# A hybrid encoder layer with a mixture of experts on one core: extra expert buffers, a split gather, the first norm by quarters, and gates with tokens on partitions

**Profile.** The page is one execution under the profiler, slowest core; times in us unless marked ns, Lnnn a source line. Parts: engine busy times, 40 slices in busy tenths (PEclk is TensorE's granted clock), DMA queues, the critical chain, the costliest instruction groups (busy, mean ns, idle before and its releaser), DMA issues.

```text
span 1685.3 us, 22795 instructions
## 1 busy us (share of the span) xinstructions
PE 1545.0 (92%) x9466; PEld 919.3 (55%) x9466; DVE 693.5 (41%) x842; ACT 391.9 (23%) x422; POOL 197.3 (12%) x129
## 2 busy tenths in 40 slices
PE   5999899898999999979999998988988988989886
PEld 4977679888989998863333422422323323224221
DVE  6768988899997465430121011101201110111111
ACT  4446455563224534320010000000100100100000
POOL 0466550002763000000000000000000000000000
PEclk9999999999999999979999999999999999999998
DMA  8593337434675665769999999999999999999996
GB/s 297 193 223 104 123 126 181 138 108 151 188 185 169 211 219 195 272 247 402 427 426 427 427 427 428 427 428 428 427 428 427 427 428 427 428 427 428 427 427 267
DMA packets 157327, 528.49 MB, mean 314 GB/s; under 512 B 43952, under 2 KB 54576, under 8 KB 107456
## 3 DMA queue, kind: packets, MB, share of 16 engines
q1 hardware_dynamic: 157248, 527.37, 80.5%
HBM read 522.09 MB, written 5.18 MB: 313 GB/s over the span
## 4 chain that ended last, share of the span: by engine, by line
PE 63%; DMA 25%; DVE 7%; ACT 3%; issue 1%; SPq 1%; DVEq 0%; ACTq 0%
DMA buf<-in_w 25%; PE acc L828 14%; PE acc L548 10%; PE acc L550 9%; PE acc L549 9%; PE acc L822 8%; PE mis L782 3%; PE acc L798 3%; DVE wlo L1127 2%; PE mis L689 1%; ACT whi L892 1%; PE mis L636 1%; SPq L500 1%; PE acc L782 1%; ACT sc L965 1%
## 5 line engine op out<-in xcount | busy, mean ns | idle before, releaser
L828 PE MATMUL acc<-buf,gT 128*64 128x512 f32 x2048 | 475.4, 600 | 41.7 <-DMA buf<-in_w 40.6
L828 PEld LDWEIGHTS acc<-buf,gT 128*64 128x64 f32 x2048 | 132.8, 136 | 369.1 <-issue 240.7
L1127 DVE TENSOR_TENSOR wlo<-raw,whi 128x2048 fp32r<-128x2048 f32 x100 | 240.1, 2401 | 129.6 <-ACT whi L892 127.8
L892 ACT ACTIVATE whi<-raw 128x2048 fp32r<-128x2048 f32 x100 | 192.0, 1920 | 312.8 <-PE acc L550 308.0
L822 PE MATMUL acc<-buf,hT 128*64 128x512 f32 x1024 | 235.1, 602 | 25.6 <-DMA buf<-in_w 15.8
L548 PE MATMUL acc<-xh,whi 128*128 128x256 f32 x640 | 186.0, 291 | 11.2 <-DVE wlo L1127 11.2
L549 PE MATMUL acc<-xl,whi 128*128 128x256 f32 x640 | 183.3, 286 | 0.0
L550 PE MATMUL acc<-xh,wlo 128*128 128x256 f32 x640 | 183.1, 286 | 0.0
L822 PEld LDWEIGHTS acc<-buf,hT 128*64 128x64 f32 x1024 | 70.3, 137 | 169.6 <-issue 126.0
L1466 DVE TENSOR_TENSOR hid<-sgm,acc 128x512 f32<-128x512 f32 x16 | 11.0, 688 | 340.2 <-PE acc L828 340.2
L1445 DVE TENSOR_TENSOR xo<-acc,xo 128x1024 f32<-128x1024 f32 x64 | 78.4, 1225 | 149.9 <-PE acc L798 149.9
(11 more groups left out here) (273 smaller groups left out, 1874.2 us busy)
## 6 DMA issues: line engine op xcount, KB each, us to landing
buf<-in_w SPq DMA_DIRECT2D x384, 1024.0 KB, 26.3
raw<-in_w_in SPq DMA_DIRECT2D x64, 1024.0 KB, 5.3
raw<-in_w_out SPq DMA_DIRECT2D x16, 1024.0 KB, 5.0
raw<-in_w_attn_up SPq DMA_DIRECT2D x8, 1024.0 KB, 5.6
raw<-in_w_ssm_up SPq DMA_DIRECT2D x8, 1024.0 KB, 5.1
Tm<-lag_scratch SPq DMA_DIRECT2D x64, 64.0 KB, 4.3
raw<-in_w_glu SPq DMA_DIRECT2D x4, 1024.0 KB, 5.2
x<-in_x SPq DMA_DIRECT2D x2, 1024.0 KB, 6.7
```

The lines of the kernel that those rows point to most:

```text
L828: ins = mm(acc[64 * h:64 * h + 64, int(w == "w3")], gT[:, 2 * k + i, SLOTS * e2:SLOTS * e2 + SLOTS], b[:, 1024 * i + 512 * h:1024 * i + 51 ...
L892: a(whi[:, n % SPL], raw[:, n % RAW], ACT.Copy).then_inc(hi_ready, 1)
L1127: tt_(wlo[:, n % SPL], raw[:, n % RAW], whi[:, n % SPL].bitcast(F32), ALU.subtract).then_inc(lo_ready, 1)
```

**Starting point.**

| what | before |
|---|---|
| median of 3 runs | 1686.45 us (1685.53 to 1686.97) |
| profiled execution | 1687.11 us, span 1685.3 us |
| mean granted TensorE clock | 0.983 |
| TensorE matmul busy | 1545.0 us, 92% |
| VectorE / ScalarE / GpSimd busy | 693.5 / 391.9 / 197.3 us |
| DMA | 528.49 MB, mean 314 GB/s |
| chain that ended last | PE 63%, DMA 25%, DVE 7%, ACT 3% |

**Reference program.**

```python
def layer(x):
    xn = rmsnorm(x, norm1)
    h  = xn @ w_in                       # columns q | k | v | u | gate_A | gate_B, 8192 of them
    A  = diff_attention(q, k, v)         # 8 heads, QK norms, two softmax maps each, head norm
    B  = s5_bidirectional(u)             # 64 groups of 16 channels, scans both ways, GELU, sigmoid GLU
    m  = sigmoid(gate_A) * (A @ w_attn_up) + sigmoid(gate_B) * (B @ w_ssm_up)
    x  = x + m @ w_out
    return x + hier_moe(rmsnorm(x, norm2))

def hier_moe(xn, ...):                   # top-1 of 4 groups, then top-2 of 4 experts in it
    for e in range(16):
        hid = silu(t @ w1[e]) * (t @ w3[e])      # w1, w3: 2048 x 1024
        out += combine[:, e:e + 1] * (hid @ w2[e])   # w2: 1024 x 2048
```

**Change tried.**

- Experts: four of the first pair's units (16 to 19) get buffers of their own, `extra`, which are used once, and the ring of 16 goes on behind them. The first gather is split: quarters 0 and 1 ahead of the first unit, quarters 2 and 3 behind units 1 and 3, and a unit waits for its own quarter only. The copy of `xn` to `xo` moves behind unit 19. The last expert's w2 is loaded by halves of the columns, so that the first half's two scatters and adds stand before the last units, and the stores follow the halves.
- First norm: scaling, transposes and the split into halves go by quarters of the features, and the gain of the norm is applied per partition after the transposes; the broadcast load of the gain (1 MB) and many small loads of parameters are replaced by a few, and two of them come three units later.
- Gates: GA, GB, AT and SS (48 units) are laid out "tok"; the merged result is then transposed, 32 transposes of 128x128.
- The squares of the QK norms are taken at other units, with one reciprocal root for all; the squares of the head norm move to ScalarE; the steps of the scan are dealt out anew.
- Router: the first and second maximum are taken for all rows at once; the mask is ready earlier, and the exponents' arguments later.

```diff
...
-    + [("w_in", GA_COL + 512 * i, 4, "feat", "GA", i) for i in range(4)]
-    + [("w_in", GB_COL, 4, "feat", "GB", 0)]
-    + [("w_attn_up", 512 * i, 2, "feat", "AT", i) for i in range(4)]
-    + [("w_in", GB_COL + 512 * i, 4, "feat", "GB", i) for i in range(1, 4)]
+    + [("w_in", GA_COL + 512 * i, 4, "tok", "GA", i) for i in range(4)]
+    + [("w_in", GB_COL, 4, "tok", "GB", 0)]
+    + [("w_attn_up", 512 * i, 2, "tok", "AT", i) for i in range(4)]
+    + [("w_in", GB_COL + 512 * i, 4, "tok", "GB", i) for i in range(1, 4)]
     + [("w_glu", 512 * i, 2, "feat", "GLU", i) for i in range(2)]
-    + [("w_ssm_up", 512 * i, 2, "feat", "SS", i) for i in range(4)]
+    + [("w_ssm_up", 512 * i, 2, "tok", "SS", i) for i in range(4)]
     + [("w_out", 512 * i, 4, "tok", "OUT", i) for i in range(4)]
...
-SCAN = {n: 3 for n in range(33, 39)} | {n: 1 for n in range(40, 46)} | {46: 2, 50: 3, 51: 3}
+SCAN = {33: 3, 34: 2, 35: 3, 36: 2, 37: 2, 38: 3, 39: 2, 40: 1, 41: 1, 42: 1, 43: 1, 44: 2, 45: 2, 50: 1, 51: 4, 52: 2}
 assert sum(SCAN.values()) == CHUNKS
 
-QK_NORM = {21: (0, 0), 23: (0, 1), 27: (1, 0), 29: (1, 1)}
+QK_SQ = {19: (0, 0), 21: (0, 1), 27: (1, 0), 28: (1, 1)}
...
+NBUF = 16
+
+EXTRA = range(16, 20)
+
+TAIL = [(j, half) for half in range(2) for j in range(4)]
+
+
+def ring(U):
+
+    return U - len(EXTRA)
 
...
+        extra = [at(f"extra{i}", r, o * K1, [P, UW]) for i, (r, o) in enumerate(
+            [("XH", 0), ("A1", 8), ("A0", 0), ("A0", 8)])]
...
                 sp.dma_start(x0[:, tt], io["x"][tt * P:(tt + 1) * P]).then_inc(x_in[tt], 16)
-                if tt == 0:
-                    sp.dma_start(ident[:], io["ident"]).then_inc(c_load, 16)
-                    sp.dma_start(n1b[:], io["norm1"].broadcast_to([P, D])).then_inc(n1_in, 16)
+            sp.dma_start(ident[:], io["ident"]).then_inc(c_load, 16)
+            sp.dma_start(n1f[:], io["norm1_features"]).then_inc(c_load, 16)
...
+            def source(q, U, tail=False):
                 w, k = EUNITS[U % NEU]
                 e = 2 * q + U // NEU
+                if tail:
+                    j, half = TAIL[U % NEU - 16]
+                    return io[w][bass.ds(e, 1), :, 1024 * half:1024 * half + 1024].rearrange(
+                        "o (a j p) c -> j p (o a) c", a=2, j=4)[j]
                 if w == "w2":
-                    src = io[w][bass.ds(e, 1), k * P:(k + 1) * P, :].rearrange("o p c -> p (o c)")
-                    dst = buf[U % NBUF][:]
-                else:
-                    src = io[w][bass.ds(e, 1), k * 2 * P:(k + 1) * 2 * P, :].rearrange("o (p i) c -> p (o i c)", p=P)
-                    dst = buf[U % NBUF][:]
-                sp.dma_start(dst, src).then_inc(landed2[U % NBUF], 16)
+                    return io[w][bass.ds(e, 1), k * P:(k + 1) * P, :].rearrange("o p c -> p (o c)")
+                return io[w][bass.ds(e, 1), k * 2 * P:(k + 1) * 2 * P, :].rearrange("o (p i) c -> p (o i c)", p=P)
+
+            def load(q, U):
+                sp.dma_start(buf[ring(U) % NBUF][:], source(q, U)).then_inc(landed2[ring(U) % NBUF], 16)
...
-                        elif U >= NBUF:
+                        elif U == EXTRA[0]:
+                            sp.wait_ge(ssq_out, 8)
+                        elif U == EXTRA[1]:
+                            sp.wait_ge(logits, 1)
+                        elif U == EXTRA[2]:
+                            sp.wait_ge(unit_used, NU)
+                        elif EXTRA[-1] < U < 36:
+                            sp.wait_ge(unit_used, NU + U - 20 + 1)
+                        elif U >= 36:
                             sp.wait_ge(unit_used, NU + U - NBUF + 1)
-                        load(0, U)
-                    with sp.Fori(1, NP) as q:
+                        if U in EXTRA:
+                            sp.dma_start(extra[U - 16][:], source(0, U)).then_inc(extra_landed[U - 16], 16)
+                        elif U < 16:
+                            sp.dma_start(buf[U][:], source(0, U)).then_inc(landed2[U], 16)
+                        else:
+                            load(0, U)
+                    with sp.Fori(1, NP - 1) as q:
                         units(q)
+                    for U in range(PU):
+                        sp.wait_ge(unit_used, (NP - 1) * PU + (NU + U - NBUF + 1))
+                        if U < NEU + 16:
+                            load(NP - 1, U)
+                        else:
+                            sp.dma_start(buf[ring(U) % NBUF][:].rearrange("p (a c) -> p a c", a=2),
+                                         source(NP - 1, U, True)).then_inc(landed2[ring(U) % NBUF], 16)
...
+            def turn_x(q):
+                pe.wait_ge([xs_act, xs_dve][q // 2], TT * (q % 2 + 1))
+                if q >= 2:
+                    pe.wait_ge(x_ready, q - 1)
+                for kk in range(4):
+                    for tt in range(TT):
+                        c = (4 * q + kk) * P
+                        ins = nc.tensor.transpose(view(mis, 1024 * (q % 2) + kk * S + tt * P, [[1, P]]), x0[:, tt, c:c + P],
+                                                  ident[:])
                 ins.then_inc(x_turned, 1)
-            pe.wait_ge(x_ready, TT)
+
+            pe.wait_ge(c_load, 32)
+            turn_x(0)
+            turn_x(1)
...
                             ins = three(acc[:, 2 * (b % 2) + m], a[0], a[1], w[0], w[1], first, last)
                 ins.then_inc(unit_used, 1)
-
+                if n < 2:
+                    turn_x(n + 2)
...
 
+                for f in range(4):
+                    if n == LAST[INDEX["SS", f]] + 2:
+                        pe.wait_ge(merged, f + 1)
+                        if f >= 2:
+                            pe.wait_ge(m_ready, f - 1)
+                        else:
+                            pe.wait_ge(y_out, NPC)
+                        for kk in range(4):
+                            for tt in range(TT):
+                                ins = nc.tensor.transpose(view(mis, 1024 * (f % 2) + kk * S + tt * P, [[1, P]]),
+                                                          gB[:, f, tt, kk * P:(kk + 1) * P], ident[:])
+                        ins.then_inc(m_turned, 1)
...
+                def scatter_tail(r):
+
+                    half, tt = divmod(r, 2)
+                    if tt == 0:
+                        pe.wait_ge([ya_out, yd_out][half], NE)
+                    if half or tt == 0:
+                        pe.wait_ge(added, 4 * NE - 4 + (r - 1 if half else 0))
+                    for h in range(2):
+                        ins = mm([acc, mis][tt][:, h], WTs[64 * h:64 * h + 64, 1, tt], ysb[64 * h:64 * h + 64, half],
+                                 start=True, stop=True)
+                    ins.then_inc(scat_done, 1)
...
-                        if U == 0:
+                        if first and U < 8 and U % 2 == 0:
+                            pe.wait_ge(gT_ready, 4 * g0 + U // 2 + 1)
+                        if not first and U == 0:
                             pe.wait_ge(gT_ready, q * 4 + (4 * g0 + 4))
                         if u == 16:
                             pe.wait_ge(hTa_ready, e + 1)
                             if not (first and e2 == 0):
                                 pe.wait_ge(added, e * 4)
-                        if u == 20:
+                        if u == (18 if tail and e2 else 20):
...
+                        if p == 0 and first and U < 16:
+                            pe.wait_ge(landed2[U], 16)
+                            b = buf[U]
+                        elif p == 0 and first and U in EXTRA:
+                            pe.wait_ge(extra_landed[U - 16], 16)
+                            b = extra[U - 16]
+                        else:
+                            t = ring(U)
+                            pe.wait_ge(landed2[t % NBUF], q * (16 * times) + 16 * (times * g0 + t // NBUF + 1))
+                            b = buf[t % NBUF]
+                        if tail and e2 and w == "w2":
+                            j, c = TAIL[u - 16]
+                            for a_ in range(2):
+                                for h in range(2):
+                                    ins = mm(acc[64 * h:64 * h + 64, 2 + c], hT[:, j, SLOTS * a_:SLOTS * a_ + SLOTS],
+                                             b[:, 1024 * a_ + 512 * h:1024 * a_ + 512 * h + 512],
+                                             start=j == 0 and a_ == 0, stop=j == 3 and a_ == 1, skip_group_check=True)
...
+                        if first and U in (1, 3):
+                            gather(0, 2 + U // 2, acc, first=True)
+                        if tail and U in (NEU + 21, NEU + 22):
+                            scatter_tail(U - NEU - 21)
...
-                for r in range(4):
-                    gather(0, r, acc, first=True)
+                for r in range(2):
+                    gather(0, r, mis, first=True)
                 pair(0, True, False)
                 with pe.Fori(1, NP - 1) as q:
                     pair(q, False, False)
```

(185 more changed lines are left out.)

159 lines of the change are left out of this document (63 added, 96 removed).

**After the run.** Change in run time: -2.3%.

The changed kernel takes 1646.5 us (median, 1645.36 to 1648.95) against 1685.99 us for the kernel before in the same comparison: a ratio of 0.9769, 95% interval 0.9757 to 0.9781, so 39.5 us less. The profiled execution has a span of 1643.6 us (before 1685.3), 41.7 us less.

The account below looks back on a forecast made before the run. TensorE's stream of units was taken to bound the kernel up to about 730 us, the expert weights at 427 GB/s after it. Savings of 13 + 6 + 7 + 9 + 3 = 38 us off 1686.5 gave 1648 us, range 1636 to 1661.

Parts of the forecast that it names:

- Experts and router: Between router and expert weights: extra units' traffic, earlier ring release and shorter router overlap in the DMA hole; 13 us saved.
- Gates: In the 48 gate units: tok units take 5.3 us against 5.7 for feat, less 32 added transposes; 9 us saved.
- Fewer VectorE operations: Between the units: fewer VectorE operations remove a few of TensorE's short waits; 3 us saved.
- Head: Start to first product: working on one quarter and loading 1 MB less brings it from 27.8 to 21 us; 7 us saved.
- Tail: Last unit's matmuls to the end: two of four scatter and add pairs move ahead; 6 us saved.
- The way in which the forecast saw a slower end: Later QK norms, scan and merge chain each stop TensorE before a unit: 45 us, about 1693 us; chance of slower 0.03.

**Why the prediction's total was right and its terms were not.**

The time was forecast at 1648 us and measured at 1646.5. The sum held by luck: two large misses, the gates' layout counted some 6 to 9 us too high and VectorE's operations 8 us too low, cancelled each other.

The measured outcome, 39.5 us, has two main causes and a third behind them. The first part of the kernel ends 20.1 us sooner, above all because VectorE's QK norms no longer stand in front of the V matrices (inputs of the S5 scan) that TensorE waits for: with the old norms and the old deal of the scan put back, the kernel was 12 us slower (ratio to the kernel before 0.9843 against 0.9769) and the first part ended 11.0 us later. The experts' weights, which bound the rest at 427 GB/s, stop less between router and experts: without the extra buffers the kernel took 9 us more, with the whole gather first 3 us more, and with both 13 us more. Third, the tail: with the old one put back alone, the kernel took 6.6 us more. The earlier start of the first product gives some 5.7 us of the 20.1; nothing was put back for it, so that share is read from the timelines and not tested.

**Experts and router: forecast 13 us, measured 13.7.** The forecast saw a hole of 39 GB/s in 740 to 760 us, put 9.8 us of extra loads and 5 us of an earlier release of the ring into it, and took them to overlap. (The first part's weights had been issued by 697 us; what ends near 730 us is TensorE's work on them.) The hole was read rightly. The stretch from the end of the first part to the gather lost 2.6 us (16.2 to 13.6; 3 were forecast for the router), and the stretch from the gather to the last unit 11.1. The overlap did not exist: without the extra buffers that stretch was 10.1 us longer, with the whole gather first 3.5 us, with both undone 13.1. So the total of this term fits partly by luck: the two parts brought 13.6 us, and 2 us and more went elsewhere. What makes the split worth less than the 6 us by which the first ring load moves is most likely another thing. In the changed kernel two quarters of the gather stand between the first units, so that two buffers come free in 5.7 us where the DMA needs 4.9 for two loads, and for 15 us it moves 318 to 342 GB/s in place of 427, some 3.5 us of traffic lost ((427 - 328) x 15 / 427). The kernel with both parts undone is still 2.0 us longer in this stretch than the kernel before (922.5 against 920.5), and that stays open. The two tail scatters between its last units (2.93 us from unit to unit in place of 2.45) do not explain it, as with the old tail put back the stretch kept its 909.4 us.

The DMA's 427 GB/s is the number on which this term stands. The Trainium skill, "DMA: Bandwidth & Descriptors", section "Where 436 GB/s comes from", has a fabric ceiling of 435 GB/s and says that for transfers from HBM to SBUF the HBM side binds at about 358, which it works out as a stack's 716 GB/s for two cores. The trace agrees with the first. It passed the second, on a chip where this program ran on one core: 427 GB/s came from HBM from 780 us to the tail, and the measurement decides. At 358 GB/s the 402.7 million bytes of expert weights would need 1125 us, an estimate from that page's figure; from the issue of the first expert load (677.2) to the last unit (1633.2) they took 956.

**Gates (the layout with tokens on the partitions): forecast 9 us, measured 2.6 in the trace, hardly more than its scatter, and nothing in the measured time.** This step failed. The forecast took a unit's time in each layout (5.3 and 5.7 us), counted 0.3 us for each of 48 units, less 4 us for the transposes, and let all of it reach the end. Its working does not close: 5.7 less 5.3 is 0.4, and 48 times 0.3 is 14.4, not 13. The spacing of the products gives 24 x 0.2275 = 5.46 and 48 x 0.119 = 5.71 us, so 0.25 us for a unit and 12 us for all. Where TensorE sets the pace that fits what was seen: with the gates laid out feat again, the kernel was 5.3 us later at unit 54 (by the start of ScalarE's conversion of that unit), after some twenty units that differ, though the same code also scattered by 3 us there. But the other units lie where VectorE sets the pace. In 400 to 500 us it is busy for 97.7% of the time; TensorE stood idle there for 2.5 us more with the shorter units, by unit 57, where the scan ends, 2.8 us were gone again, and from there to the end of the first part the layouts stayed level, the transposes of the merged result included. With the feat layout put back alone, the kernel took 1645.6 us, a ratio of 0.9766 (0.9750 to 0.9782) against 0.9769.

**Fewer VectorE operations: forecast 3 us, measured 11.** This step named the cause, TensorE's waits for VectorE, and called them short; its size was wrong by almost a factor of four. The profile before held the number: in the list of waits TensorE waited 8.9 us for V, 6.3 of them in one piece, and 11.2 us for `wlo`, 6.8 of them at the start, the rest in one wait of 4.3. A QK norm of one piece is 7.0 us of VectorE work without a break, put between a unit's low part and the V matrices. In the changed kernel only a piece's square and sum are taken there, at other units, and one root serves all four pieces. The wait for V fell from 8.9 to 1.2 us, and with the old norms back it was 9.1. The norm's place also made VectorE and GpSimd work on V matrices at once, where VectorE's operations took 1.47 to 1.65 us in place of 0.69, and it let TensorE stand still for 6.3 us, behind which its granted clock was 0.50 for some 2 us. With the old norms and scan back, the kernel lost 9.5 us between units 24 and 27, before the scan and the head norm begin, so these are the QK norms' doing; what the new deal of the scan and the head norm are worth each, some 2 us together, was not taken apart.

**Head: forecast 7 us, measured 7.9 at the first product and 5.5 to 5.7 behind it.** The first product moved from 27.82 to 19.93, yet from unit 6 on the changed kernel is only 5.5 to 5.7 us ahead. TensorE was busy without a gap from 20 us on, so the other 2.2 us went into its stream: its first three units took 20.9 us in place of 18.7. The transposes of two quarters now come between them, two groups of eight, each of which sets two products 0.91 us apart in place of 0.12, 1.6 us together. The rest is that more of the first products run at the slow spacing, 0.213 us in place of 0.119: 19 of them against 13, 0.6 us. In the kernel before, the granted clock of that stretch is 0.50; in the changed one the rows say 1.00 for it, so the reason there stays open. With the extra buffers taken out, which changes nothing here, only 3 products were slow, and unit 6 came 1.9 us sooner: this part of the head is scatter. The forecast had counted the start of the first product as the gain and left the transposes out.

**Tail: forecast 6 us, measured 8.0 in the trace and 6.6 by putting the old tail back.** Two scatters and adds now stand between the last units, and the two that are left write to different banks, so that the second scatter no longer waits for the first add. The forecast had only the first of the two. The loads by halves of the columns cost nothing that shows: both forms took 909.4 us from the gather to the last unit.

The way in which the forecast saw a slower end, new chains that stop TensorE in front of a unit, did happen in small: 3.7 us of waits for the scan and the output matrices that were not there before.

**What to carry to other kernels.**

A stage in which two engines are both over 90% busy has two bounds: before a saving on one of them is counted, ask in which of its stretches the other one is the one that waits. Look for a single long wait in the list of waits (here 6.3 us in one piece) before many short ones; here it went when a block of work was split and moved to other units. Where a stream of loads sets the end, count only the time in which it stands still or runs slowly; buffers that are used once can fill that hole up to their own traffic (here 10.1 us won for 9.8 us of traffic).

**What the runs showed of the hardware.**

A DMA share near 1 does not mean full rate. In 730 to 745 us of the changed kernel the share was 0.92 to 0.99, and the engines moved 318 to 342 GB/s; from 780 to 1000 us the share was 1.01 and the rate 427. Six loads were issued in 730 to 746 us, with a median of 7.6 us from issue to landing, where the median over the kernel is 26.0; so few loads stood in the queue. Read the GB/s beside the share.

VectorE and GpSimd slowed each other. VectorE's operations on a V matrix (128x512 floats) took 0.69 us where GpSimd stood idle, and 1.47 to 1.65 us where GpSimd worked on its own V matrix, whose operations of 1.11 us then took 1.43. With the old norms put back, this doubled one V matrix from 4.3 to 8.7 us.

One product of 512 columns in tok units followed the next after 0.2275 us at the granted clock of 1.00, that is 2.4 GHz. The Trainium skill, "TensorE: Matmul & The Clock Gate", section "Back-to-back issue gap", gives 518 cycles for a single gap of 512 columns, 0.216 us, and about 0.131 us for a sustained stream. This trace lies near the first figure, 5% above it, and far from the second.
